# Norms of the delta-rule and attention cores: row sums over all partitions, or column sums with tokens on the partitions

## The edit

Squares are computed as before. Then, before: a product of a 128x128 matrix of ones with the squares (512 columns) gives each sum on every partition; ScalarE takes the root of 512 columns and VectorE the reciprocal of 512 or 1024 columns; the result multiplies the data. After: each 128x128 piece of squares is the stationary operand and one column of ones the moving one, so a piece gives one column of 128 token sums; root and reciprocal act on 8 (or 4) columns; then one product per column (the column broadcast to 128x128 as stationary operand, the identity as moving one) spreads it over all partitions into PSUM, which the multiplication reads. The spread is a new TensorE step (j = 1 for queries and keys, j = 29 for delta outputs). The wait of TensorE's step 2 goes from the root to the finished norm. A few semaphores elsewhere are dropped or renamed.

```diff
+        def token_sums(b, sq, n):
+            for i in range(n):
+                last = mm(ps[:, b, i:i + 1], sq[:, i // 2, (i % 2) * P:(i % 2 + 1) * P], ones[:, 0:1])
+            return last
+        def spread(b, inv):
+            for i in range(4):
+                last = mm(bank_e(b)[:, i, :], wide(inv[:, i:i + 1], [P, P]), ident)
+            return last
...
# TensorE, delta core
             if j == 0:
                 te.wait_ge(c_sq, p + 1)
-                mm(ps[:, b0, :], ones, d.sqb[:, 0:2, :]).then_inc(c_ssum, 1)
-                mm(ps[:, b1, :], ones, d.sqb[:, 2:4, :]).then_inc(c_ssum, 1)
+                token_sums(b0, d.sqb, 8).then_inc(c_ssum, 1)
+            elif j == 1:
+                te.wait_ge(c_inv, p + 1)
+                spread(b0, d.inv[:, 0:4])
+                spread(b1, d.inv[:, 4:8]).then_inc(c_nbc, 1)
             elif j == 2:
-                te.wait_ge(c_root, 2 * p + 2)
+                te.wait_ge(c_norm, p + 1)
...
             elif j == 28:
                 te.wait_ge(o_sq, p + 1)
-                mm(ps[:, b1, :], ones, d.sqb[:, 0:2, :]).then_inc(o_sum, 1)
+                token_sums(b1, d.sqb, 4).then_inc(o_sum, 1)
+            elif j == 29:
+                te.wait_ge(o_inv, p + 1)
+                spread(b1, d.inv[:, 8:12]).then_inc(o_nbc, 1)
...
# TensorE, attention core
             if j == 0:
                 te.wait_ge(c_sq, 8 + p + 1)
+                token_sums(d.banks[0], d.sqb, 8).then_inc(c_ssum, 1)
+            elif j == 1:
+                te.wait_ge(c_inv, 8 + p + 1)
                 for i in range(2):
-                    mm(ps[:, d.banks[i], :], ones, d.sqb[:, 2 * i:2 * i + 2, :]).then_inc(c_ssum, 1)
+                    last = spread(d.banks[i], d.inv[:, 4 * i:4 * i + 4])
+                last.then_inc(c_nbc, 1)
...
# ScalarE, delta core, step 0 (step 28 and attention alike)
-                for i, b in enumerate((b0, b1)):
-                    se.wait_ge(c_ssum, 2 * p + i + 1)
-                    se.activation(d.sqb[:, 2 * i:2 * i + 2, :], ps[:, b, :].rearrange("p (a t) -> p a t", a=2),
-                                  ACT.Sqrt, bias=Pm("eps_rms")).then_inc(c_root, 1)
+                se.wait_ge(c_ssum, p + 1)
+                se.activation(d.inv[:, 0:8], ps[:, b0, 0:8], ACT.Sqrt, bias=Pm("eps_rms")).then_inc(c_root, 1)
...
# VectorE, delta core (attention alike)
             if j == 0:
-                ve.wait_ge(c_root, 2 * p + 2)
-                link.wrote(ve.reciprocal(sqb, sqb))
+                ve.wait_ge(c_root, p + 1)
+                ve.reciprocal(d.inv[:, 0:8], d.inv[:, 0:8]).then_inc(c_inv, 1)
             elif j == 1:
-                stt(d.src[:, 0:2], d.src[:, 0:2], float(P) ** -0.5, sqb[:, 0:2], ALU.mult, ALU.mult)
-                ve.tensor_tensor(d.src[:, 2:4], d.src[:, 2:4], sqb[:, 2:4], ALU.mult).then_inc(c_norm, 1)
+                ve.wait_ge(c_nbc, p + 1)
+                stt(d.src[:, 0:2], d.src[:, 0:2], float(P) ** -0.5, rows(b0), ALU.mult, ALU.mult)
+                ve.tensor_tensor(d.src[:, 2:4], d.src[:, 2:4], rows(b1), ALU.mult).then_inc(c_norm, 1)
...
             elif j == 28:
                 ve.wait_ge(o_root, p + 1)
-                link.wrote(ve.reciprocal(sq, sq))
-                link.wrote(stt(d.dst, d.dst, Pm("onorm"), sq, ALU.mult, ALU.mult))
+                ve.reciprocal(d.inv[:, 8:12], d.inv[:, 8:12]).then_inc(o_inv, 1)
             elif j == 29:
+                ve.wait_ge(o_nbc, p + 1)
+                link.wrote(stt(d.dst, d.dst, Pm("onorm"), rows(b1), ALU.mult, ALU.mult))
```

More of the change, by code:

```diff
@@ L457, in build @@
     gemm_done, acc_free_act, acc_free_dve = sem("gemm_done"), sem("acc_free_act"), sem("acc_free_dve")
-    xT_transposed, identr_done = sem("xT_transposed"), sem("identr_done")
+    xT_transposed = sem("xT_transposed")
     squared, ssq_done, root_done = sem("squared"), sem("ssq_done"), sem("root_done")
@@ L468, in build @@
     demod_done, ssm_out, y_done, y_added = sem("demod_done"), sem("ssm_out"), sem("y_done"), sem("y_added")
-    z_gelu, z_hi_done, z_lo_done = sem("z_gelu"), sem("z_hi_done"), sem("z_lo_done")
+    z_hi_done, z_lo_done = sem("z_hi_done"), sem("z_lo_done")
     merged_sum, merged_hi_done, merged_lo_done = sem("merged_sum"), sem("merged_hi_done"), sem("merged_lo_done")
@@ L479, in build @@
     tile_lo_dve, tile_lo_pool = sem("tile_lo_dve"), sem("tile_lo_pool")
-    small_hi_done, small_lo_done, ab_done, ab_added = sem("small_hi_done"), sem("small_lo_done"), sem("ab_done"), sem("ab_added")
-    beta_done, decay_act, decay_dve, decay_sums = sem("beta_done"), sem("decay_act"), sem("decay_dve"), sem("decay_sums")
+    small_hi_done, small_lo_done, ab_done, ab_added = (sem("small_hi_done"), sem("small_lo_done"), sem("ab_done"),
+                                                      sem("ab_added"))
+    decay_act, decay_dve, decay_sums = sem("decay_act"), sem("decay_dve"), sem("decay_sums")
     taps_done, qkv_done = sem("taps_done"), sem("qkv_done")
@@ L494, in build @@
     half_hi, half_lo_dve, half_lo_pool = sem("half_hi"), sem("half_lo_dve"), sem("half_lo_pool")
+    c_inv, c_nbc, o_inv, o_nbc = sem("core_inv"), sem("core_inv_bcast"), sem("out_inv"), sem("out_inv_bcast")
     res_added = sem("res_added")
@@ L537, in __init__ @@
             self.sqb = at(at0, 4, T)
+            self.inv = at(194.5 + 0.125 * (p % 2), 16)
             (self.WK, self.V0, self.S, self.WN, self.QD, self.KD, self.V1) = (at(at0 + 14 + i, 2, P) for i in range(7))
@@ L813, in tokens @@
             t, g = j // 4, j % 4
-            if j == 0:
-                te.wait_ge(identr_done, 1)
             if t:
@@ L896, in decay_step @@
         def decay_step():
-            te.wait_ge(beta_done, 1)
             te.wait_ge(decay_dve, 4)
@@ L1206, in scalar_program @@
         se.wait_ge(const_loaded, 16)
-        se.activation(identr, ident, ACT.Copy).then_inc(identr_done, 1)
+        se.activation(identr, ident, ACT.Copy)
         se.wait_ge(params_loaded, 16)
@@ L1252, in branch @@
                 se.wait_ge(y_added, c + 1)
-                se.activation(uT[:, c, :], uT[:, c, :], ACT.Gelu_apprx_tanh).then_inc(z_gelu, 1)
+                link.wrote(se.activation(uT[:, c, :], uT[:, c, :], ACT.Gelu_apprx_tanh))
         def branch_tick(n, s):
@@ L1285, in scalar_program @@
             branch(*step)
+        link.settle()
         for h in range(2):
-            se.wait_ge(z_gelu, 8)
             cs = slice(4 * h, 4 * h + 4)
@@ L1430, in scalar_program @@
         ab = ps[:, 4, 0:64].rearrange("p (t s h) -> p h t s", t=2, s=2)
-        se.activation(beta_, ab[:, :, :, 1], ACT.Sigmoid).then_inc(beta_done, 1)
+        se.activation(beta_, ab[:, :, :, 1], ACT.Sigmoid)
         def decays(j):
@@ L1506, in delta_step @@
                 se.wait_ge(o_sum, p + 1)
-                se.activation(sq, ps[:, b1, :].rearrange("p (a t) -> p a t", a=2), ACT.Sqrt, scale=1.0 / P,
+                se.activation(d.inv[:, 8:12], ps[:, b1, 0:4], ACT.Sqrt, scale=1.0 / P,
                               bias=Pm("eps_rms")).then_inc(o_root, 1)
@@ L1559, in attention_step @@
                 se.activation(d.sqb, d.src, ACT.Square).then_inc(c_sq, 1)
[L1560 to L1563, removed]
+                se.wait_ge(c_ssum, 8 + p + 1)
+                se.activation(d.inv[:, 0:8], ps[:, d.banks[0], 0:8], ACT.Sqrt, scale=1.0 / P,
+                              bias=Pm("eps_rms")).then_inc(c_root, 1)
             elif j in (2, 3):
@@ L2073, in delta_step, with rows @@
             b0, b1 = d.b0, d.b1
-            sqb = d.sqb
             hs = d.heads
+            def rows(b):
+                return ps[:, b, :].rearrange("p (a t) -> p a t", a=2)
             if j == 0:
-                ve.wait_ge(c_root, 2 * p + 2)
-                link.wrote(ve.reciprocal(sqb, sqb))
+                ve.wait_ge(c_root, p + 1)
+                ve.reciprocal(d.inv[:, 0:8], d.inv[:, 0:8]).then_inc(c_inv, 1)
             elif j == 1:
-                link.settle()
-                stt(d.src[:, 0:2], d.src[:, 0:2], float(P) ** -0.5, sqb[:, 0:2], ALU.mult, ALU.mult)
-                ve.tensor_tensor(d.src[:, 2:4], d.src[:, 2:4], sqb[:, 2:4], ALU.mult).then_inc(c_norm, 1)
+                ve.wait_ge(c_nbc, p + 1)
+                stt(d.src[:, 0:2], d.src[:, 0:2], float(P) ** -0.5, rows(b0), ALU.mult, ALU.mult)
+                ve.tensor_tensor(d.src[:, 2:4], d.src[:, 2:4], rows(b1), ALU.mult).then_inc(c_norm, 1)
             elif j == 2:
@@ L2131, in delta_step @@
             elif j == 28:
-                sq = sqb[:, 0:2]
                 ve.wait_ge(o_root, p + 1)
-                link.wrote(ve.reciprocal(sq, sq))
-                link.settle()
-                link.wrote(stt(d.dst, d.dst, Pm("onorm"), sq, ALU.mult, ALU.mult))
+                ve.reciprocal(d.inv[:, 8:12], d.inv[:, 8:12]).then_inc(o_inv, 1)
             elif j == 29:
+                ve.wait_ge(o_nbc, p + 1)
+                link.wrote(stt(d.dst, d.dst, Pm("onorm"), rows(b1), ALU.mult, ALU.mult))
```

(8 more changed lines are left out.)

## The computation

```python
def l2_norm(x):                                    # queries and keys of the delta block
    return x * lax.rsqrt(jnp.sum(x * x, axis=-1, keepdims=True) + EPS)

def rms_norm(x, w):
    return x * lax.rsqrt(jnp.mean(x * x, axis=-1, keepdims=True) + EPS) * w
...
# gated_deltanet: q, k of shape (1, 256, 16, 128)
q = l2_norm(q) * (128 ** -0.5)
k = l2_norm(k)
...                                                # chunked delta rule gives o
o = rms_norm(o, out_norm_w) * silu(z)
# chunk_band_attention
q = rms_norm(proj[..., :2048].reshape(1, 256, 16, 128), q_norm_w)
k = rms_norm(proj[..., 2048:4096].reshape(1, 256, 16, 128), k_norm_w)
```

## Where the time went without the edit

| | before |
|---|---|
| median of 3 runs | 3741.57 us (3739.3 to 3742.92) |
| profiled execution: time, span | 3746.52 us, 3745.2 us |
| granted TensorE clock, whole span | 0.895 |
| TensorE busy, whole span | 3100.6 us (83%) |
| VectorE busy, whole span | 2279.3 us (61%) |
| reciprocals 128x1024 of queries and keys, VectorE | 16, 6.55 us each |
| reciprocals 128x512 of the core outputs, VectorE | 8, 3.35 us each |
| matmuls 128x512 float32, TensorE, 2380 to 3746 us | 80 (40 products), 40.9 us busy |
| TensorE's waits from 2380 us on, for the output halves of L2385 / for L2101 / for L1505 | 3.4 us (1) / 3.4 us (1) / 10.3 us (8) |

### One profiled run, no edit

One profiled execution on the slowest core, in us unless ns is written; L12 is line 12 of the kernel. 1 busy time (PEld: TensorE's weight loads), 2 busy tenths in 40 slices (PEclk: granted clock), 3 DMA queues, 4 the chain that ended last, 5 costly groups with the idle time before them and its releaser, 6 DMA issues.

```text
span 3745.2 us, 43879 instructions
## 1 busy us (share of the span) xinstructions
PE 3100.6 (83%) x17636; PEld 2436.3 (65%) x17636; DVE 2279.3 (61%) x3221; ACT 1149.8 (31%) x2183; POOL 1563.8 (42%) x1344
## 2 busy tenths in 40 slices
PE   6656777798877787877788777998888889899999
PEld 6655766798833333333333333898888889899998
DVE  4897777754567767745454443575555544565663
ACT  3323323344311111111000002443333333455553
POOL 1744999322355555555555552132222222221122
PEclk8878888899989989898988888898888889999999
DMA  4322333444599999999999997232222213444443
GB/s 163 135 90 82 110 107 106 156 169 147 209 395 421 421 421 419 420 410 380 421 422 421 421 422 284 102 124 91 90 91 91 91 65 116 158 166 161 158 151 142
DMA packets 118859, 838.03 MB, mean 224 GB/s; under 512 B 12929, under 2 KB 14977, under 8 KB 17921
## 3 DMA queue, kind: packets, MB, share of 16 engines
q0 software_dynamic: 73728, 536.90, 34.7%
q1 hardware_dynamic: 40320, 287.33, 21.6%
q10 hardware_dynamic: 4608, 10.99, 0.8%
HBM read 833.08 MB, written 2.10 MB: 223 GB/s over the span
## 4 chain that ended last, share of the span: by engine, by line
PE 53%; DMA 21%; DVE 11%; POOL 10%; issue 2%; ACT 2%; ACTq 0%; DVEq 0%; POOLq 0%
PE ps L616 53%; DMA float_at<-v_tab,float_at 20%; DVE float_at L1661 6%; POOL float32r_at L2255 2%; POOL float_at L2291 2%; POOL float_at L2294 2%; POOL float_at L2298 1%; POOL float_at L2299 1%; POOL float_at L2330 1%; DVE float32r_at L1637 1%; DVE float_at L2188 1%; POOL float_at L2341 0%; DMA float_at<-x 0%; DVE float_at L2000 0%; PE ps L632 0%
## 5 line engine op out<-in xcount | busy, mean ns | idle before, releaser
L616 PE MATMUL ps<-float32r_at 128*128 128x256 f32 (+1 forms) x12832 | 1718.8, 295 | 219.4 <-DVE float_at L1831 66.9
L616 PEld LDWEIGHTS ps<-float32r_at 128*128 128x128 f32 x12832 | 1646.4, 199 | 263.7 <-issue 206.2
L616 PE MATMUL ps<-float_at 128*128 128x512 f32 (+6 forms) x4596 | 1443.1, 485 | 399.1 <-DMA float_at<-v_tab,float_at 244.8
L616 PEld LDWEIGHTS ps<-float_at 128*128 128x128 f32 (+2 forms) x4596 | 786.2, 215 | 1014.8 <-issue 630.5
L2255 POOL TENSOR_TENSOR float32r_at<-float_at,float32r_at 128x512 fp32r<-128x512 f32 x348 | 484.0, 1401 | 1330.8 <-ACT float32r_at L1155 1330.8
L1637 DVE TENSOR_TENSOR float32r_at<-float_at,float32r_at 128x512 fp32r<-128x512 f32 x740 | 648.5, 919 | 380.5 <-ACT float32r_at L1155 380.3
L2000 DVE CUSTOM_DVE_ANT_0 float_at<-float_at 128x2048 f32<-128x2048 f32 x256 | 583.4, 2292 | 390.7 <-DMA float_at<-u_tab,float_at 384.3
L1155 ACT ACTIVATE float32r_at<-float_at 128x512 fp32r<-128x512 f32 x1088 | 602.1, 620 | 426.4 <-PE ps L616 426.3
L2341 POOL DMA_INDIRECT float_at<-v_tab,float_at x256 | 378.1, 1477 | 484.2 <-PE ps L616 465.7
L2330 POOL DMA_INDIRECT float_at<-u_tab,float_at x256 | 330.8, 1292 | 109.9 <-issue 76.4
L1661 DVE SCALAR_TENSOR_TENSOR float_at<-float_at 128x256 f32<-128x256 f32 (+4 forms) x574 | 330.4, 591 | 31.0 <-POOL float_at L2363 14.0
(11 more groups left out here) (213 smaller groups left out, 1284.2 us busy)
## 6 DMA issues: line engine op xcount, KB each, us to landing
float_at<-weights SPq DMA_DIRECT2D x272, 1024.0 KB, 4.8
float_at<-u_tab,float_at POOLq DMA_INDIRECT x256, 12.4
float_at<-v_tab,float_at POOLq DMA_INDIRECT x256, 12.5
float_at<-x ACTq DMA_DIRECT2D x2, 1024.0 KB, 18.3
float_at<-bcT ACTq DMA_DIRECT2D x8, 256.0 KB, 2.8
float_at<-x ACTq DMA_DIRECT2D x1, 2048.0 KB, 7.6
float_at<-rel_rev ACTq DMA_DIRECT2D x1, 2048.0 KB, 10.2
out<-float_at SPq DMA_DIRECT2D x8, 256.0 KB, 2.5
```

Of the source, the lines that this page charges most:

```text
L616: return te.matmul(out_, lhsT, rhs, start=start, stop=stop, skip_group_check=True)
```

## Measured

Slower: a run takes 0.94% more time than it did.

The changed kernel took 3776.68 us (median; 3772.48 to 3783.56) against 3741.12 us for the kernel before: ratio 1.0094, 95% interval 1.0083 to 1.0106, that is 35.6 us slower. Its profiled execution has a span of 3771.2 us, 26 us longer than before's 3745.2 us. Up to the first delta core that execution happened to be 4.4 us ahead (the first square of queries and keys starts at 2399.7 us against 2404.1 us), in a part that the change doesn't touch, so from there on the trace shows 30 us. The other 5 us aren't located: the profiled execution of the kernel before took 5 us more than its median, the changed kernel's 4 us less.

The account below looks back on a forecast made before the run. TensorE was taken to bound both stretches (busy 99.6% of attention, 88% of delta). Queries and keys +27, outputs +21, given back -8 made +40 us, rounded down to +38: 3780 us, range 3757 to 3800.

Parts of the forecast that it names:

- A one-column product costs as much as one of 128 columns, 0.21 us: TensorE's new sums and spreads: few columns are no cheaper than 128, about 0.107 us an instruction, 0.21 us a product.
- Queries and keys cost 1.7 us a core, 27 us over 16 cores: Query and key norms: 16 products of 0.21 us less 2 of 0.85 us, +1.7 us a core, +27 us over 16.
- Outputs cost 2.5 to 3 us a core, 21 us over eight: Delta steps 28 and 29, low clock: TensorE waits for sums, root and reciprocal (0.5 us), then spreads; +21 us for eight.
- Reciprocals mostly beside the path, 8 us given back: 132 us of VectorE reciprocals mostly beside the path; first core, last outputs (3.4 us waits each) and a few waits: -8 us.
- The way to the other side: One-column products almost free, VectorE relieved of 132 us, forced parts some 6 us a pair shorter: about 3725 us; faster 0.09.

Follow-up runs that it names:

- the kernel without a second fall: The changed kernel with the outputs' spread issued after eight pieces of the next projection and output sums moving 128 columns of ones: 3769.9 us, ratio 1.0074.

## Looking back

### Why the prediction was right

The main cause is TensorE's own added instructions in stretches that TensorE bounds. The change replaced 40 sum products of 512 columns by 160 one-column sums and 160 spreads; the profile shows +33.0 us of TensorE's busy time (39.8 + 34.1 - 40.9), and the kernel became 35.6 us slower. The attention stretch grew by 11.9 us and the delta stretch by 18.5 us.

In the attention stretch the cause is shown. With three of every four spreads left out and every hand-off between engines kept, the time fell from 3776.7 to 3754.2 us, and the attention stretch went back from 497.3 us to 485.0 us, against 485.4 us before. The added products that stay in it, an estimate of 3.5 us, are paid by VectorE's relief: with the reciprocals alone cut short in the kernel before, this stretch was 3.0 us shorter.

In the delta stretch that kernel gave back only 7.0 us, and the period from one core's output to the next was 99.0 us against the change's 98.9 us. There the cause isn't shown by one run but read from a sum over the kernels. Once a period, in the forced steps, the granted clock falls to 0.50, for 27.3 us in the kernel before (the first fall); where the outputs are normed in the new way it mostly falls again behind their sums, for 3.4 us (the second fall). The sum adds the instructions at full clock (0.107 us each, an old sum at 0.85 us), the stall in which TensorE waits for the short root and reciprocal of the outputs, and half of the change in low-clock time, as if TensorE were busy in all of it. It is an estimate, in us a period; the kernel before has 95.7.

| what is new in the kernel | instructions | stall | clock | sum | measured |
|---|---|---|---|---|---|
| queries, keys and outputs (the change) | 2.5 | 0.7 | 0 | +3.2 | +3.2 |
| outputs alone | 0.9 | 0.7 | +1.7 | +3.3 | +3.3 |
| queries and keys alone | 1.7 | 0 | -1.7 | 0 | -0.1 |
| the change with one spread of four | 0.7 | 0.7 | +1.7 | +3.1 | +3.3 |
| the change, spreads of the outputs issued later, in turn | 2.5 | 0 | 0 or +1.7 | +2.5 or +4.2 | +2.3 or +4.1 |
| the same with output sums of 128 columns | 2.5 | 0 | 0 | +2.5 | +3.1 |

The sums meet the periods within 0.6 us. In the changed kernel the clock was low for 27.3 us a period, as before, so what its period gained is instructions (2.5 us) and stall (0.7 us), as far as the estimate goes.

- *A one-column product costs as much as one of 128 columns, 0.21 us* (two instructions at 0.107): right. Sixteen one-column instructions took 1.71 us up to the next one, 0.107 us each. All 320 were busy 39.8 us, 0.124 us each with those at the low clock; with 64 columns in place of one the kernel took 3775.5 us, no more. The Trainium skill, in "TensorE: Matmul & The Clock Gate", section "LDWEIGHTS (loading the stationary operand)", gives the load time as the weight's columns over 1.2 in ns; for 128 columns that is an estimate of 107 ns. This trace agrees at the full clock: sixteen instructions of 64 moving columns, each with a load of 128, also took 1.71 us. At a granted clock of 0.50 eight spread instructions took 1.71 us, 0.214 us each.
- *Queries and keys cost 1.7 us a core, 27 us over 16 cores*: near for attention, where the stretch grew by 11.9 us, 1.5 us a core. It missed for the delta block. With queries and keys alone in the new way, the steady delta period was 95.6 us against 95.7 us before: the granted clock was low for 23.9 us a period in place of 27.3 us and paid for the work. All of that kernel's delta stretch grew by 4.9 us, not by 13.6 us.
- *Outputs cost 2.5 to 3 us a core, 21 us over eight, through sums, a stall of 0.5 us and spreads at the low clock*: right in size, in part by luck. With outputs alone the kernel took 3761.0 us, 19 us slower, and the delta period grew by 3.3 us; the stall was 0.68 us, the table load hidden. But the prediction put these steps at a low clock that the kernel before doesn't have there: its clock rises 1.1 us ahead of the output square (2828.24 us), and old and new sums both ran at 1.00. The spreads ran at 0.50 since the new steps draw a second fall of the clock, for 3.4 us, which I hadn't named. Windows of TensorE in the kernel before, then in the changed one (its square at 2836.44 us):

```profile
2823.94:2827.04 3.10, 2.63 (x12) 0.50 0.00 0
2827.44:2830.44 3.00, 1.56 (x9) 1.00 0.00 0
```

```profile
2835.64:2838.64 3.00, 1.15 (x10) 1.00 0.00 0
2839.14:2842.14 3.00, 3.00 (x15) 0.50 0.00 0
```

- *Both together*: the two halves alone are 19 and 21 us slower, the whole change 35.6 us, and the intervals allow a plain sum. The delta stretch alone shows that they don't just add in a period: it is 98.9 us with both, and 99.0 us with outputs alone. In the changed kernel the second fall of 3.4 us is made up for by a first fall 3.4 us shorter.
- *Reciprocals mostly beside the path, 8 us given back*: right. With them cut short in the kernel before, 127 us less of reciprocals on VectorE moved the time by 9.7 us (6 to 13). In the changed kernel it is 69.5 us in place of 74.3 us from the last output square to the last residual addition, since the wait of 3.4 us for the last output half is gone. The other wait that I had counted, 3.4 us in the first delta core, mostly stayed: with the one behind it, it went from 4.6 to 3.4 us.
- *The way to the other side*, cheap one-column products and shorter forced parts, didn't come: neither half of it held.

That the measured 3776.7 us lies so near to the 3780 us forecast is luck in part. The queries and keys of the delta block cost some 9 us less than I had added up, and 5 of the 35.6 us stand in no stretch that the two traces compare.

What stays open is why the first fall ends 3.4 us sooner in some kernels (the change, and queries and keys alone) and not in others (outputs alone, one spread of four, the kernel without a second fall). Nor is the price of the second fall in the whole time settled: the kernel without it was 6 us faster than the same kernel with it, within the measurement's uncertainty.

### What to carry to other kernels

Count a product by its stationary operand when it moves few columns: a 512-column sum split into four one-column sums of 128x128 pieces costs TensorE the same (39.8 us busy in all against 40.9 us), and the products that spread the result back come on top. Moving work from an engine that is 60% busy to one that bounds the stretch costs what it costs there; 127 us of reciprocals saved on VectorE were worth 10 us, while 74 us of new instructions on TensorE in place of 41 us made the kernel 36 us slower. When a part with waits runs at the low clock, add up the low-clock time of one period before dividing a change of that period among its parts: nine products less left a period of 98.9 us at 99.0 us, because the clock stayed low for 3.4 us more.

### What the runs showed of the hardware that I had not expected

TensorE's clock moved with what it had just done, not only with its idle time. In the same place of the same period, 1.4 us of waiting and then eight sum instructions in 0.88 us were followed by full clock when these moved 128 columns each (as were two of 512 columns in the kernel before), and by 3.4 us at 0.50 when they moved one column. A pause of 0.6 us behind the sums drew the same fall with 128 columns.

The steady delta period kept almost one length (98.8 to 99.0 us) with outputs alone, with both halves, with three quarters of the spreads left out and with wider sums, while the low time in it was 27.3 or 30.7 us. With queries and keys alone it had the length of the kernel before (95.6 against 95.7 us), with 23.9 us low in place of 27.3 us. In the kernel with the spread of the outputs issued later, after eight pieces of the next projection, it alternated between 98.0 and 99.8 us, with first falls of 23.9 and 27.3 us. The Trainium skill, in "TensorE: Matmul & The Clock Gate", section "What's actually happening", says that the window in which the activity is watched runs freely and doesn't reset when a kernel starts. These rows fit that, since the same instructions met the rise of the clock at two different places in alternate periods, but no run here isolates it.
